# Scan loop of a two-block transformer kernel: uneven pairs of dense products, and a phase step split over ScalarE and GpSimd

**Trace summary.** One profiled execution on the slowest core, in us unless ns is written; L12 is line 12 of the kernel. 1 busy time (PEld: TensorE's weight loads), 2 busy tenths in 40 slices (PEclk: granted clock), 3 DMA queues, 4 the chain that ended last, 5 costly groups with the idle time before them and its releaser, 6 DMA issues.

```text
span 1571.8 us, 14675 instructions
## 1 busy us (share of the span) xinstructions
PE 1280.6 (81%) x5254; PEld 914.9 (58%) x5254; DVE 958.2 (61%) x1852; ACT 344.5 (22%) x703; POOL 505.1 (32%) x400
## 2 busy tenths in 40 slices
PE   6989899999999999999999998556665555566554
PEld 4766677888888888886788886222222222222221
DVE  6888886142301000323522369998898998989877
ACT  2533252221200000122402222111111211111111
POOL 2466673000000000000000225665555555555550
PEclk9999999999999999999999999887788787877886
DMA  6222233344344444332253299999999999999994
GB/s 255 82 107 80 81 129 113 108 138 160 135 160 155 142 158 161 134 108 82 92 183 116 101 422 421 422 422 421 421 422 421 422 421 422 422 421 422 422 421 203
DMA packets 55166, 390.15 MB, mean 248 GB/s; under 512 B 6208, under 2 KB 6528, under 8 KB 8384
## 3 DMA queue, kind: packets, MB, share of 16 engines
q0 software_dynamic: 37680, 272.38, 41.8%
q1 hardware_dynamic: 16416, 114.44, 20.2%
q10 hardware_dynamic: 1008, 2.52, 0.4%
HBM read 388.27 MB, written 1.05 MB: 248 GB/s over the span
## 4 chain that ended last, share of the span: by engine, by line
PE 54%; DMA 21%; DVE 15%; POOL 5%; issue 2%; ACT 2%; ACTq 0%; DVEq 0%; POOLq 0%
DMA ring<-in_expert,arena 16%; PE psD L965 14%; PE psD L1011 7%; PE psD L398 7%; PE psD L915 5%; DMA arena<-in_expert,arena 5%; PE psD L984 4%; POOL arena L1995 2%; PE psB L1842 2%; PE psD L1333 2%; DVE ring L2008 1%; POOL feat L1995 1%; PE psD L589 1%; PE psD L904 1%; DVE arena L2008 1%
## 5 line engine op out<-in xcount | busy, mean ns | idle before, releaser
L965 PE MATMUL psD<-feat,ring 128*128 128x256 f32 (+1 forms) x1120 | 246.1, 380 | 3.8 <-DVE feat L352 3.2
L965 PEld LDWEIGHTS psD<-feat,ring 128*128 128x128 f32 x1120 | 211.9, 190 | 34.2 <-issue 4.5
L1995 POOL DMA_INDIRECT feat<-in_expert,arena x77 | 114.1, 1482 | 190.7 <-DVE arena L1970 159.7
L1995 POOL DMA_INDIRECT arena<-in_expert,arena x102 | 123.1, 1207 | 120.3 <-DVE arena L1970 73.0
L2207 POOL DMA_DIRECT2D feat<-in_pq x1 | 0.6, 582 | 460.9 <-PE psN L328 460.9
L2008 DVE CUSTOM_DVE_ANT_0 arena<-arena,feat 128x1024 f32<-128x1024 f32 x102 | 121.8, 1221 | 40.6 <-DMA arena<-in_expert,arena 40.6
L915 PE MATMUL psD<-feat,ring 128*128 128x256 f32 (+1 forms) x576 | 136.0, 394 | 0.3 <-ACT feat L951 0.3
L1842 PE MATMUL psB<-arena 128*128 128x512 f32 x128 | 82.9, 807 | 58.5 <-ACT arena L1902 58.5
L915 PEld LDWEIGHTS psD<-feat,ring 128*128 128x128 f32 x576 | 110.2, 194 | 26.4 <-issue 9.2
L398 PE MATMUL psD<-feat,ring 128*128 128x256 f32 x512 | 110.8, 379 | 0.0
L1011 PE MATMUL psD<-feat,ring 128*128 128x256 f32 x512 | 110.7, 379 | 0.0
(11 more groups left out here) (540 smaller groups left out, 2173.4 us busy)
## 6 DMA issues: line engine op xcount, KB each, us to landing
ring<-in_w SPq DMA_DIRECT2D x107, 1024.0 KB, 4.8
arena<-in_expert,arena POOLq DMA_INDIRECT x102, 23.6
feat<-in_expert,arena POOLq DMA_INDIRECT x77, 20.0
feat<-in_xT SPq DMA_DIRECT2D x2, 544.0 KB, 4.5
arena<-in_w_akv POOLq DMA_DIRECT2D x1, 1024.0 KB, 5.3
feat<-in_memT POOLq DMA_DIRECT2D x1, 1024.0 KB, 8.7
feat<-in_pq POOLq DMA_DIRECT2D x1, 1024.0 KB, 5.1
out<-feat SPq DMA_DIRECT2D x4, 256.0 KB, 4.9
```

The costliest lines, as they stand in the source:

```text
L965: mm = nc.tensor.matmul(psD[:, 2 * (c % 2) + m, 0:T], ring[:, c % RING, k, m * P:(m + 1) * P], x[:, k], start=(k == 0), stop=(k == KT - 1))
L1995: (nc.gpsimd.indirect_dma_start(GPAIR[b], None, a["expert"], bass.IndirectOffsetOnAxis(ap=EID[:, t, c:c + 1], axis=0)) .then_inc(s_gb[b], 16))
```

**Old kernel.**

| | before |
|---|---|
| median of 3 runs | 1574.13 us (1572.68 to 1576.23) |
| profiled execution | 1573.54 us, span 1571.8 us |
| PE busy | 1280.6 us (81%) |
| DVE busy | 958.2 us (61%) |
| POOL busy | 505.1 us (32%) |
| ACT busy | 344.5 us (22%) |

**Task.**

```python
proj = xn @ w_in[l]                      # q, k, v, r, a_low, u, z_gla, z_ssm
...
dt = jnp.exp(log_step.astype(jnp.float32))[:, None]
mag = jnp.exp(ar * dt)
lam_re, lam_im = mag * jnp.cos(ai * dt), mag * jnp.sin(ai * dt)
...
# x_t = Lbar x_{t-1} + Bbar u_t ; y_t = Re(C x_t) + D u_t (per group of 16 channels)
bu_re = jnp.einsum('bcgh,gnh->bcgn', uf, bb_re)
bu_im = jnp.einsum('bcgh,gnh->bcgn', uf, bb_im)
acc_re, acc_im, x_re, x_im = lax.associative_scan(
    _complex_combine, (lam_b_re, lam_b_im, bu_re, bu_im), axis=1)
...
y = jnp.einsum('bcgn,ghn->bcgh', s_re, cr) - jnp.einsum('bcgn,ghn->bcgh', s_im, ci)
```

**Modification.** Even pairs get 23 dense steps and odd pairs 19 (the sum of two stays 42), and the output products move from behind the sixth step of an odd pair to the end of the even pair before it. The first phase step, TURN minus a rounding constant minus PROD, is taken from VectorE (except for the first table): ScalarE subtracts the constant in one more activation, GpSimd subtracts PROD. GpSimd does this at the end of the second tile of an odd pair (for table 1, after tile 0), in program order ahead of the additions of the next tile.

```diff
-EARLY, PAIR, LATE, SIX = 16, 21, 6, 6
-KEYS = EARLY + 16 * PAIR + 44
+EARLY, EVEN, ODD, LATE, FIRSTS = 16, 23, 19, 6, 23
+BEFORE = [EARLY + EVEN * ((p + 1) // 2) + ODD * (p // 2) for p in range(17)]
+KEYS = BEFORE[16] + 44
...
-    def s5_turns_act(g):
+    def s5_turns_act(g, link):
...
             ins = nc.scalar.activation(PROD[:, i], TIME[:, :], ACT.Identity, scale=LT[:, 2, j:j + 1])
+        if g:
+            link(ins)
+            ins = nc.scalar.activation(TURN, TURN, ACT.Identity, bias=-MAGIC)
         ins.then_inc(s_kp, 1)
...
-        nc.vector.wait_ge(s_kp, g + 1)
-        link(nc.vector.scalar_tensor_tensor(out=TURN, in0=TURN, scalar=MAGIC, in1=PROD, op0=ALU.subtract,
-                                            op1=ALU.subtract))
+        nc.vector.wait_ge(s_kp, 2 * g + 1)
+        if g == 0:
+            link(nc.vector.scalar_tensor_tensor(out=TURN, in0=TURN, scalar=MAGIC, in1=PROD, op0=ALU.subtract,
+                                                op1=ALU.subtract))
...
+        def turn(g):
+            nc.gpsimd.wait_ge(s_kp, 2 * g)
+            nc.gpsimd.tensor_tensor(TURN, TURN, PROD, ALU.subtract).then_inc(s_kp, 1)
...
             if j:
                 back(j - 1)
+            if j == 0 or j + 1 in range(STAB, ST - STAB, STAB):
+                turn((j + 1) // STAB + 1)
...
         for p in range(ST // 2):
-            drain(halves(EARLY + PAIR * p + 9))
+            drain(halves(BEFORE[p] + 9))
             g = (p + 1) // 2
             if p % 2 and g < ST // STAB:
                 s5_table_act(g, link)
-                drain(halves(EARLY + PAIR * p + 16))
+                drain(halves(BEFORE[p] + 16))
                 if g + 1 < ST // STAB:
-                    s5_turns_act(g + 1)
+                    s5_turns_act(g + 1, link)
...
         for p in range(ST // 2):
             s5_bu(p)
-            fill(SIX)
-            if p >= 3 and p % 2:
-                s5_y((p - 3) // 2)
-            fill(PAIR - SIX)
+            if p >= 2 and p % 2 == 0:
+                fill(FIRSTS)
+                s5_y(p // 2 - 1)
+            fill(BEFORE[p + 1] - filled[0])
```

More of the change, by code:

```diff
@@ L2239, in _ @@
         act.wait_ge(s_ltc, 1)
-        s5_turns_act(0)
+        s5_turns_act(0, link)
         gate_low_act()
@@ L2245, in _ @@
         gate_up_act(1)
-        s5_turns_act(1)
+        s5_turns_act(1, link)
         gate_up_act(2)
@@ L2253, in _ @@
                 s5_table_act(g, link)
-                drain(halves(EARLY + PAIR * p + 16))
+                drain(halves(BEFORE[p] + 16))
                 if g + 1 < ST // STAB:
-                    s5_turns_act(g + 1)
+                    s5_turns_act(g + 1, link)
             if p == ST // 2 - 2:
                 gate_act(link)
-            drain(halves(EARLY + PAIR * (p + 1)))
-        drain(halves(EARLY + PAIR * (ST // 2) + LATE))
+            drain(halves(BEFORE[p + 1]))
+        drain(halves(BEFORE[ST // 2] + LATE))
         act.wait_ge(s_ye, 8)
```

**Effect.** New time over old: 0.9953, so close to no change.

| | before | after |
|---|---|---|
| median | 1574.13 us (1572.68 to 1576.23, 5 runs) | 1566.07 us (1565.76 to 1568.16, 5 runs) |
| ratio, 95% interval | | 0.9953 (0.9941 to 0.9966) |
| profiled execution | 1573.54 us, span 1571.8 us | 1565.76 us, span 1564.0 us |
| six double pairs with a phase step | 153.33 us | 141.86 us |

The kernel became 8.06 us faster. A double pair is an even pair and the odd pair behind it; "six double pairs" runs from the first input product of pair 2 to that of pair 14, in each profile.

The account below looks back on a forecast made before the run. TensorE should pace the scan but waits for VectorE in even pairs; removing this saves at most 15.3 us (153.3 to 138.0). Less 4 and 1.3 us, about 10 us is gained: 1564 us, range 1559 to 1570.

Parts of the forecast that it names:

- The bound: Scan stage: TensorE should set the pace but runs dry every even pair, held by VectorE, and its clock then dips.
- The ceiling: Six double pairs with a phase step: 23.0 us each without idle time, 138.0 instead of 153.3 us, at most 15.3 us gained.
- the 5.3 us that I took off: Deductions from the ceiling in the scan loop: 4 us for two double pairs with late phases, 1.3 us for small waits.
- The change takes 2.36 us from VectorE: Even pair's VectorE chain: the table steps' first subtraction, 2.36 us ahead of the second rotation, leaves VectorE.
- The price on GpSimd: GpSimd, ahead of the next rotation: about 3.7 us for a 1088-wide subtraction, twice the 1.83 us of 544.
- The late phase: ScalarE's table and phase activations take some 9 us in the shortened odd pair; phase arrives 2 to 4 us into the even pair.
- Four us for late evictions in two double pairs: Two double pairs with no eviction between ScalarE's table and phase: a product or the output products wait, 4 us off.
- The gain should pass to the end: Stages after the scan loop start from TensorE's finish, so the gain of about 10 us should reach the end.
- The other way, 1581 us: GpSimd, stuck on the late phase, delays rotation and output products; even pairs take 17 us, kernel 1581 us; slower given 0.06.

**Why the prediction was right on the gain, and where its steps failed.**

Predicted were 1564 us (1559 to 1570) and a gain of about 10 us; measured were 1566.07 us and 8.06 us. The main cause of the gain is the order of TensorE's work: the output products at the end of the even pair, helped by two more dense steps there, make the even pair last as long on TensorE as VectorE's chain of 12.0 us, so TensorE seldom runs dry in it. With the new order alone and the phase step left on VectorE, the six double pairs with a phase step (an even pair and the odd pair behind it, six times) took 138.11 us and the kernel 1560.58 us (0.9924 of before): TensorE's idle time there fell from 14.4 to 5.4 us, and its busy time for the same products from 138.9 to 132.7 us, as its mean granted clock rose from 0.94 to 0.98. With the output products alone moved, 21 steps in every pair, they took 138.99 us. With the phase step moved alone they took 154.56 us against 153.33 us before (ratio 1.0004, 0.9984 to 1.0024). The other half of the change gives nothing by itself and, on top of the order, costs the loop 141.86 - 138.11 = 3.75 us.

1. *The bound: right. The ceiling: mis-sized, and its agreement with a run is luck.* I said that TensorE waits in even pairs for VectorE and loses clock behind the wait, and that without the waits six double pairs would take 138.0 us instead of 153.3 us. TensorE's idle time was there (14.4 us of the 153.3 us), and so was the loss of clock (odd pairs at 0.77 to 0.88 in four of six). The new order alone took 138.11 us, but not because the waits were gone, for 5.4 us of them were left. 138.0 us is no floor: with GpSimd's subtraction left out the loop took 134.59 us, and TensorE's work in it at full clock 129.5 us, as three double pairs with value projections are shorter (19.2 to 21.8 us there) than the two pairs that I took 23.0 us from. So the ceiling was about 23.9 us and not 15.3 us, and the losses of the whole change against it 12.4 us (141.86 - 129.47) and not the 5.3 us that I took off. The two errors nearly cancel in the gain of 10 us.

2. *"The change takes 2.36 us from VectorE": wrong as a relief.* This is the term that failed. The step left VectorE, but what replaced it in the same chain is longer: with the phase moved alone, VectorE waits 2.37 us for GpSimd in pair 6, and its four small steps then take 3.81 us instead of 1.75 us, beside GpSimd's two additions and one multiplication. Over the six double pairs VectorE spends 24.9 us on the phase with all of it on VectorE, and 30.7 us (20.8 busy, 9.9 waiting) in the whole change.

3. *The price on GpSimd: the size was off, the mechanism under-counted.* I took 3.7 us for the 1088-wide subtraction, twice the 1.83 us of 544 elements; it measured 2.59 us on average. What I left out is that VectorE's instructions take longer beside it. In pair 6 of the whole change a scan (L640) starts just behind GpSimd's subtraction; the two views are the timelines of GpSimd and of VectorE (start us, us, engine, line, operation, tiles):

```profile
126.32 2.48 POOL L672 TENSOR_TENSOR feat<-feat 128x1088 f32<-128x1088 f32 x1
```

```profile
126.50 2.89 DVE L640 TENSOR_TENSOR_SCAN arena<-arena 128x272 f32<-128x272 f32 x1
```

   The scan of 272 elements (0.96 us on average in the kernel before, and 0.70 to 0.73 us where none of GpSimd's arithmetic ran beside it) takes 2.89 us and ends 0.6 us after the subtraction does. The Trainium skill, page "SBUF — State Buffer", section "SBUF: two separate sides", says that a VectorE instruction with two SBUF inputs contends with a GpSimd instruction that reads SBUF, and that whichever started first holds the shared ports for its whole length. The trace agrees: the scan lasts as if it had stood still until the subtraction ended at 128.80 us, while VectorE's multiplications that read one input from PSUM take 0.71 to 0.73 us in the whole loop, beside GpSimd or not.

4. *The late phase: right in kind, late by more.* I expected the phase 2 to 4 us into the even pair; ScalarE had it ready 4.3 to 5.0 us into four of the six even pairs (4.8 us in pair 2), and 3.6 and 0.3 us into the other two, and in the six double pairs GpSimd waits 10.7 us in all for ScalarE.

5. *Four us for late evictions in two double pairs: right in size and place, but not to be had by itself.* Pairs 2 and 10 took 15.14 and 14.87 us, 3.6 us over twice 13.22 us, and with GpSimd's subtraction left out they still took 15.15 and 14.88 us, with TensorE waiting for an eviction. But with an eviction let in between ScalarE's two jobs they fell only by 1.3 and 0.65 us, as GpSimd's step stands close behind, and the loop did not get shorter (141.94 us).

6. *"The gain should pass to the end": right for all behind the loop (0.2 us of difference), wrong for its last two pairs.* With fewer steps left for the last pair, TensorE waits for the last tile's rotation on GpSimd. The chain of waits at the end of the loop, in the kernel after:

```profile
242.96 1.88 POOL arena L668
244.84 0.14 issue
244.97 2.04 PE psN L617 x32
```

   The stretch from pair 14 to the end of these products took 29.84 us instead of 28.32 us. That is 1.5 us of loss that I had not counted. The forecast of 10 us came close since the loop gave 11.47 us, 1.5 us more than I forecast, and this loss and a slower opening in the profiled execution (2.35 us, in code that wasn't edited) stand against it.

7. *The other way, 1581 us: it did not come, and its sum was off.* No even pair took 17 us (11.2 to 15.1 us). Six double pairs of 27.4 us would make 164.4 us, 11.1 us over 153.3 us and not 6.6 us, so 1585 us: the 26.3 us that I compared with is one double pair, and the six average 25.6 us.

**What to carry to other kernels.**

Where an engine waits in one of two alternating stages for a chain that is shorter than the other stage, move work of the waiting engine into the short stage before making the chain shorter: moving 2 us of output products was worth 14.3 us of the loop (153.33 to 138.99 us), and no engine had to do more. Of these, 8.0 us were idle time of TensorE and 6.3 us its busy time, at a mean granted clock of 0.98 instead of 0.94. An operation moved to another engine shortens a chain only if its inputs are there in time and if the new place doesn't hold up the chain's remaining steps; here its wait and the slower steps behind it (6.2 us in pair 6, with the phase moved alone) replaced 4.1 us. Try the parts of such a change one by one, since one of them can pay for the other unseen.

**What the runs showed of the hardware.**

Four small VectorE steps of 272 elements with two inputs in SBUF took 1.74 us in the kernel before, where GpSimd was idle; 2.81 us with GpSimd's subtraction left out, where the multiplication that rotates a tile back (R2) ran on GpSimd beside the first of them; and 3.80 us in the whole change where they waited for GpSimd's subtraction, with two additions and an R2 beside them. In the kernel before, the wide subtraction on VectorE (1088 elements) took 1.29 us in the opening, where GpSimd was idle, and 2.42 us in the loop, beside an R2, so taking it away saved less than its own length: with no subtraction on either engine VectorE's phase work fell by 1.3 us a table (8.0 us over six), not by 2.42 us. GpSimd's subtraction of 1088 elements cost 2.59 us and its multiplication of 544 elements, one operand of which is repeated, 1.78 to 1.83 us on average (single ones 1.53 to 1.89 us), so its time doesn't follow from the number of elements alone.
